# A depthwise convolution's 31 taps, done on three engines or on VectorE alone

## The diff under test

All 31 taps of each chunk are done by VectorE into the two PSUM accumulators. ScalarE's products (8 for each of the 8 chunks), GpSimd's additions of them, their buffers and semaphores go. The join at the end of a chunk adds the bias alone, so VectorE still has two closing instructions for each chunk.

```diff
 # GpSimd
-            n = 0
-            for c in range(C + 1):
-                if c < C:
-                    acc = aside[c % 2]
-                    for k in range(HELP):
-                        n += 1
-                        pool.wait_ge(prod_ready, n)
...
-                        ins.then_inc(prod_free, 1)
-                    pool.wait_ge(prod_free, n)
-                    pool.sem_inc(aside_ready, 1)
+            for c in range(2, C + 1):
                 if c == 2:
                     pool.wait_ge(conv_done, 2)
 # ScalarE, after the sigmoid of chunk c
-                act.wait_ge(*read(("a", c)))
-                for k in range(HELP):
-                    if n >= 3:
-                        act.wait_ge(prod_free, n - 2)
-                    act.activation(prod[n % 3], u[:, c, k:k + T], ACT.Copy,
-                                   scale=wdwT[:, k * C + c:k * C + c + 1]).then_inc(prod_ready, 1)
-                    n += 1
 # VectorE
                 glu(c)
                 dve.wait_ge(*read(("a", c)))
-                for k in range(HELP, KW):
+                for k in range(KW):
                     if step >= 2:
                         dve.wait_ge(conv_step, step - 1)
-                    acc = bank(6 + (k - HELP) % 2)
+                    acc = bank(6 + k % 2)
                     src = u[:, c, k:k + T]
                     w = wdwT[:, k * C + c:k * C + c + 1]
-                    if k < HELP + 2:
+                    if k < 2:
                         ins = dve.tensor_scalar(acc, src, w, None, ALU.mult)
                     else:
                         ins = dve.scalar_tensor_tensor(acc, src, w, acc, ALU.mult, ALU.add)
                     ins.then_inc(conv_step, 1)
                     step += 1
-                even, odd = 6 + (KW - 2 - HELP) % 2, 6 + (KW - 1 - HELP) % 2
-                dve.wait_ge(aside_ready, c + 1)
+                even, odd = 6 + (KW - 2) % 2, 6 + (KW - 1) % 2
                 dve.wait_ge(conv_step, step - 1)
-                dve.scalar_tensor_tensor(cv[:, c, :], bank(even), vcol("conv_b_dw", c), aside[c % 2],
-                                         ALU.add, ALU.add).then_inc(conv_step, 1)
+                dve.tensor_scalar(cv[:, c, :], bank(even), vcol("conv_b_dw", c), None, ALU.add).then_inc(conv_step, 1)
```

More of the change, by code:

```diff
@@ L56 @@
 BIG = 1.0e30
-HELP = 8
 VROWS = {}
@@ L180, in build @@
         wdwT = R5[:, 512:512 + KW * C]
-        aside = [R5[:, 1024:1536], R5[:, 1536:2048]]
-        prod = [SS[:, :, :].rearrange("p a t -> p (a t)"), AT[:, :, :].rearrange("p a t -> p (a t)"), R5[:, 0:512]]
         musum = rms
@@ L229, in build @@
         conv_done = sem("conv_done")
-        prod_ready = sem("prod_ready")
-        prod_free = sem("prod_free")
-        aside_ready = sem("aside_ready")
         pool_chain = sem("pool_chain")
```

## The program it belongs to

```python
def conformer_conv(h, w_in, b_in, w_dw, b_dw, ln_g, ln_b, w_out, b_out):
    u = h @ w_in + b_in                       # (512, 2048)
    a, gt = jnp.split(u, 2, axis=-1)
    u = a * jax.nn.sigmoid(gt)
    u = lax.conv_general_dilated(             # 31 taps, causal, each channel by itself
        u, w_dw[:, None, :], window_strides=(1,), padding=[(CONV_KERNEL - 1, 0)],
        dimension_numbers=('NWC', 'WIO', 'NWC'), feature_group_count=D_MODEL) + b_dw
    uf = u.astype(jnp.float32)
    mu = jnp.mean(uf, axis=-1, keepdims=True)
    var = jnp.mean(jnp.square(uf - mu), axis=-1, keepdims=True)
    un = ((uf - mu) * lax.rsqrt(var + EPS) * ln_g + ln_b).astype(h.dtype)
    return jax.nn.silu(un) @ w_out + b_out
```

## The kernel as it stood

| what | before |
|---|---|
| median of 3 runs | 2212.91 us (2204.26 to 2215.03) |
| the profiled execution, its own time | 2204.82 us |
| its span | 2203.1 us |
| TensorE busy | 2016.4 us (92%) |
| VectorE busy | 623.6 us (28%) |
| ScalarE busy | 346.7 us (16%) |
| GpSimd busy | 103.8 us (5%) |
| share of TensorE in the chain of waits | 85% |
| DMA, mean over the span | 217 GB/s |

### One profiled run, no edit

The page is one execution under the profiler, slowest core; times in us unless marked ns, Lnnn a source line. Parts: engine busy times, 40 slices in busy tenths (PEclk is TensorE's granted clock), DMA queues, the critical chain, the costliest instruction groups (busy, mean ns, idle before and its releaser), DMA issues.

```text
span 2203.1 us, 19134 instructions
## 1 busy us (share of the span) xinstructions
PE 2016.4 (92%) x8023; PEld 1043.1 (47%) x8023; DVE 623.6 (28%) x1096; ACT 346.7 (16%) x577; POOL 103.8 (5%) x102
## 2 busy tenths in 40 slices
PE   5999989897999999999799768998969999999995
PEld 4446534447454444443334357434455444444443
DVE  2896220314122222222211132113141222222223
ACT  2332310211111111110130020002011111111111
POOL 0464100000000000000000000000000000000000
PEclk9999999996999999999999965999979999999998
DMA  9124420110999999999422200032026999999992
GB/s 327 62 78 151 168 77 3 74 58 21 345 395 395 392 395 395 393 393 395 168 76 76 76 1 1 0 115 76 0 79 243 392 394 395 395 391 395 395 393 81
DMA packets 204463, 476.99 MB, mean 217 GB/s; under 512 B 7646, under 2 KB 8044, under 8 KB 203980
## 3 DMA queue, kind: packets, MB, share of 16 engines
q1 hardware_dynamic: 203088, 470.84, 57.3%
q0 software_dynamic: 496, 2.49, 0.3%
q10 hardware_dynamic: 780, 2.29, 0.3%
HBM read 471.39 MB, written 4.19 MB: 216 GB/s over the span
## 4 chain that ended last, share of the span: by engine, by line
PE 85%; DVE 6%; SPq 3%; ACT 2%; DMA 2%; issue 1%; ACTq 0%; DVEq 0%
PE PS L400 25%; PE PS L499 18%; PE PS L347 11%; PE PS L513 9%; PE PS L550 6%; PE PS L535 5%; SPq L801 3%; PE PS L366 2%; PE PS L647 1%; DMA ring<-in_moe_w_up 1%; PE PS L523 1%; PE PS L740 1%; DVE dg L1145 1%; DVE hT L1148 1%; PE PS L719 1%
## 5 line engine op out<-in xcount | busy, mean ns | idle before, releaser
L400 PE MATMUL PS<-hT,ring 128*128 128x512 f32 x768 | 336.4, 601 | 16.1 <-DVE hT L1148 15.1
L400 PEld LDWEIGHTS PS<-hT,ring 128*128 128x128 f32 x768 | 147.8, 193 | 203.9 <-issue 199.0
L499 PE MATMUL PS<-ring,xg 128*64 128x512 f32 x1024 | 227.7, 595 | 6.3 <-DMA ring<-in_moe_w_gate 2.8
L499 PE MATMUL PS<-ring,hT 128*64 128x512 f32 x1024 | 226.8, 595 | 4.0 <-issue 2.0
L513 PE MATMUL PS<-ring,hT 128*64 128x512 f32 x1024 | 226.8, 595 | 2.7 <-ACT hT L984 2.7
L1315 DVE TENSOR_TENSOR xT<-PS,xT 128x512 f32<-128x512 f32 x256 | 158.5, 682 | 11.7 <-PE PS L535 11.7
L499 PEld LDWEIGHTS PS<-ring,xg 128*64 128x64 f32 x1024 | 74.6, 137 | 138.7 <-issue 138.1
L499 PEld LDWEIGHTS PS<-ring,hT 128*64 128x64 f32 x1024 | 74.2, 137 | 135.4 <-issue 132.4
L513 PEld LDWEIGHTS PS<-ring,hT 128*64 128x64 f32 x1024 | 70.8, 137 | 135.2 <-issue 127.7
L1339 DVE TENSOR_TENSOR ylo<-PS,yhi 128x1024 fp32r<-128x1024 f32 x32 | 39.2, 1225 | 300.7 <-ACT yhi L989 300.7
L535 PE MATMUL PS<-onehotT,yhi 128*128 128x512 f32 x256 | 114.2, 446 | 3.9 <-DVE ylo L1339 3.6
(11 more groups left out here) (229 smaller groups left out, 1925.5 us busy)
## 6 DMA issues: line engine op xcount, KB each, us to landing
ring<-in_moe_w_gate SPq DMA_DIRECT2D x128, 1024.0 KB, 14.8
ring<-in_moe_w_up SPq DMA_DIRECT2D x128, 1024.0 KB, 14.2
ring<-in_moe_w_down SPq DMA_DIRECT2D x128, 1024.0 KB, 14.4
ring<-in_xa_w_kv SPq DMA_DIRECT2D x16, 1024.0 KB, 7.3
ring<-in_gla_w_in SPq DMA_DIRECT2D x12, 1024.0 KB, 14.6
ring<-in_conv_w_in SPq DMA_DIRECT2D x8, 1024.0 KB, 14.8
ring<-in_xa_w_q SPq DMA_DIRECT2D x8, 1024.0 KB, 6.9
ring<-in_xa_w_o SPq DMA_DIRECT2D x8, 1024.0 KB, 6.8
```

Source lines behind the costliest of these rows:

```text
L400: mm = pe.matmul(bank(b), w[:, k * 512 + m * P:k * 512 + (m + 1) * P], src[:, k, :], start=(k == 0), stop=(k == C - 1))
L499: mm = pe.matmul(PS[e * SL:(e + 1) * SL, kind * BANK:(kind + 1) * BANK], x[:, k, (2 * (p % 2) + e) * SL:(2 * (p % 2) + e + 1) * SL], ring[ ...
```

## Forecast, written ahead of the run

TensorE was taken to bound the stage, tied to VectorE by the PSUM banks with about 1 us of slack. The price of 36 us for the banks plus 1 us for clock gave 2249 us, range 2239 to 2258.

## On the chip

New time over old: 1.017, so slower.

The changed kernel takes 2248.28 us (median of 4 runs, 2238.67 to 2251.33), and the kernel before 2208.59 us (4 runs, 2204.23 to 2215.03). The ratio of their means is 1.017 (95% interval 1.0125 to 1.0214), that of the two medians 1.018: slower by 1.7 to 1.8%. In 13 further runs, made beside the experiments, the kernel before has a median of 2211.91 us (2203.20 to 2215.69); against these the difference is 36.4 us. The profiled execution of after took 2247.02 us, its span is 2245.2 us; that of before was one of the fastest, 2204.82 us.

What follows compares the result with a forecast made beforehand.

Steps and rivals of the forecast that it cites:

- 36 us of lost bank time: Convolution stage: TensorE waits for PSUM banks; third memory unit starts at 223.8 us instead of 187.8, 36 us late.
- 1 us of clock: TensorE around its stalls: a pause may lower its granted clock for a while, 1 us added.
- The spacing and its sum: VectorE's gatings: eight more taps add 5.3 us per chunk, spacing 17.30 to 22.6 us, last gating ends at 223.8 us.
- The rest of the convolution is covered: Behind the third memory unit: two units cover the convolution; TensorE reaches the total at about 265 us, VectorE ends near 246.
- a second bound: End of the stage: the convolution would outlast the memory work by 17 us; not the price, which is the banks' 36 us.
- Nothing from the engines that were spared: ScalarE and GpSimd in the convolution: what they are spared is off the path.
- The strongest counter-argument: VectorE's taps: without GpSimd's additions a tap takes 0.5 us, spacing stays 17 us, time near 2210 us; given little.
- Nothing given back: Everything after the stage, weights included, starts from TensorE's releases of the ring and moves as a block; no time returned.

## Looking back

### Why the prediction was right

The forecast was 2249 us, from 36 us of lost bank time and 1 us of clock; measured were 2248.28 us. The mechanism was right and the terms can be checked one by one. That the total fits to within 1 us is in part luck: the four runs of the changed kernel spread over 12.7 us, the difference to the kernel before is 39.7 or 36.4 us by which of its two sets of runs is taken, and the clock cost 1 us more than forecast.

**Main cause.** TensorE fills two PSUM banks for each chunk of 128 channels, in a rotation of six, and one of the two comes free only when VectorE gates that chunk, that is, multiplies what lies in the bank by the sigmoid of the other. VectorE gates the next chunk after it has ended the taps of the last. Eight more taps for each chunk put the gatings 22.57 us apart instead of 17.30 us. Before, the last one ended 1 us ahead of TensorE's need, so all of 7 x 5.27 = 36.9 us, less that 1 us, falls on TensorE. In the changed kernel it pauses five times (0.7, 8.6, 7.0, 6.2 and 5.6 us), and a gating ends each pause; the other 8 us of its delay passed in slower units between the pauses. The proof is the kernel in which ScalarE copied the a-projections out of their banks and VectorE kept all 31 taps, its gatings equally far apart: the five pauses went, the total started at 247.4 us instead of 265.6 us, and the time fell from 2248.3 to 2233.8 us.

**The spacing and its sum.** The gatings were forecast 22.6 us apart and came 22.57 us apart, for the taps still follow each other every 0.658 us. The third piece of memory work behind the projections, the last that waits for a gated bank, was to start 36 us late. Counted from the start of the projections it started 222.04 - 48.38 = 173.7 us in, against 187.7 - 50.1 = 137.6 before: 36.1 us late. With only four taps moved it came 17.6 us late and the kernel took 2235.3 us, against 2211.9 us.

**The rest of the convolution is covered.** The forecast had it end near 246 us and TensorE at the total of the LayerNorm at 265 us, that is 195.9 and 214.9 us from the start of the projections; measured were 195.4 and 217.2 us. (The changed kernel's stage began 1.7 us earlier, so the bare times, 243.8 and 265.6 us, fit the second better than they should.) So the length of the convolution did not set the time. It gives a second bound below, which the forecast put at 17 us: with the a-banks freed by ScalarE, TensorE still waited 17.8 us for the end of the convolution and the sum over it, and that kernel stayed 22 us slower than the one before. The two bounds overlap and do not add, so freeing the banks brought back only 18 us of this stage's 38. With four taps moved the convolution ended at 225.5 us, too early to delay anything, and the kernel was still 23 us slower: in its stage the banks, with the clock behind their pauses, were the whole reason.

**Nothing from the engines that were spared.** With the eight taps left out altogether, so that ScalarE and GpSimd were spared the help and VectorE had its old work, the kernel took 2211.44 us against 2211.91 us, and 21 taps took 13.92 us against 13.91 us. The strongest counter-argument, that GpSimd's additions slowed VectorE and the time would stay near 2210 us, is refuted by it. The Trainium skill ("SBUF — State Buffer", SBUF: two separate sides) says that VectorE and GpSimd lock each other out when a VectorE instruction works in a two-port mode, or has two SBUF inputs while GpSimd reads SBUF. A tap reads one tensor from SBUF and its accumulator from PSUM, so it is not of the second kind; the trace, with 13.91 us against 13.92 us, shows no lockout of either.

**Nothing given back.** The forecast saw nothing behind the stage that gives time back. The start of the output projection, counted from the start of the input projections, is a clean measure of the stage: 258.3 - 50.1 = 208.2 us before, 294.7 - 48.4 = 246.4 us after, 228.2 us with the a-banks freed by ScalarE, 228.4 us with four taps moved and 208.2 us with the taps left out. The changes by this measure, 38.2, 20.0, 20.2 and 0.0 us, stand beside 36.4, 21.9, 23.3 and -0.5 us between the medians (before: that of the 13 runs made beside the experiments). What the stage loses the kernel loses, to within 3.1 us.

**Mis-sized, by 1 us.** The loss by a lower TensorE clock after the pauses was put at 1 us, without a row. Behind the last pause TensorE took 43.52 us to the total instead of 41.35 us, 2.2 us more. The windows of the changed kernel show the granted clock around it: 0.73 of 2.4 GHz in the pause, so partly at the lower level of 1.2 GHz, 0.88 in the unit behind, 1.00 after that.

```profile
216.50:222.00 5.50, 0.00 (x0) 0.00 (x0) 5.43 (x10) 0.54 (x1) 0.69 (x1) 0.73 0.80 277
222.00:238.00 16.00, 15.96 (x34) 7.18 (x35) 16.00 (x25) 0.63 (x2) 0.58 (x1) 0.88 0.10 36
238.00:265.00 27.00, 27.00 (x127) 23.77 (x126) 5.77 (x9) 2.36 (x4) 1.26 (x1) 1.00 0.45 156
```

(Columns: window, its length, busy time and count of PE, PEld, DVE, ACT and POOL, granted clock as a share of 2.4 GHz, DMA share, GB/s.) The slow units behind the earlier pauses, 8 us together, cost nothing beyond the 36 us: TensorE waited less at the next gating for them. That is why the pauses shrink from 8.6 to 5.6 us though the gatings keep their distance.

### What to carry to other kernels

An engine that looks fully busy and an engine that ends early can still be tied to one another in between, by the buffers that one frees for the other. Before moving work onto the second, look for the instruction that releases the first one's buffer, take the spacing of that instruction, and multiply its growth by the number of spacings (7 for 8 chunks); the slack to take off is that of the last turn, and not the idle time at the end of the stage (here 1 us against 25). If such work has to be moved, let a spared engine free the buffer: one copy for each chunk on ScalarE gave 14.5 us back. Then price the next bound as well, here the length of the convolution, which kept the other 22 us.

### What the runs showed that was not expected

The spans of the two first profiles differ by 42.1 us, more than the medians. Part of it is no effect of the change. The kernel with the eight taps left out has the same first stage as the kernel before, to 0.0 us, and its profiled span is 2210.8 us against 2203.1 us. More than half of these 7.7 us lies in the linear attention of layer 1. From the start of the projection ahead of it to the start of the one behind it the kernel before takes 1376.41 - 1198.70 = 177.7 us, the one with the taps left out 182.0, the changed one 181.3, the one with the a-banks freed by ScalarE 181.4 and the one with four taps moved 185.0 us. TensorE comes there from a pause of 27.9 us, at a granted clock of 0.50, which is the lower level of 1.2 GHz. Windows of the first 80 matmuls or so behind it, before, with the taps left out, and after:

```profile
1281.50:1295.30 13.80, 13.06 (x82) 10.82 (x82) 4.33 (x9) 0.60 (x1) 0.00 (x0) 0.87 0.00 1
```

```profile
1284.30:1303.00 18.70, 17.69 (x71) 14.37 (x72) 4.03 (x8) 0.82 (x2) 0.00 (x0) 0.50 0.00 0
```

```profile
1320.60:1341.70 21.10, 20.40 (x82) 16.66 (x82) 4.75 (x9) 0.60 (x1) 0.00 (x0) 0.50 0.00 0
```

Some 82 matmuls took 13.1 us at a mean of 0.87 in the kernel before, where the clock rose after the first 3.5 us, and 20.4 us at 0.50 in the changed kernel, where it stayed low. The Trainium skill ("TensorE: Matmul & The Clock Gate", What's actually happening) has the throttled clock as the default and activity as what releases it. The rows agree with the two levels, but not with the release alone: in the changed kernel TensorE was busy for 20.4 of the 21.1 us and stayed at the lower one. Why it rose sooner in one execution than in the others was not tried. The clock goes with the spread of runs of one kernel: of the 13 runs of the kernel before, the three of 2203.2 to 2204.7 us had a mean granted clock of 0.946 or 0.947, those of 2211 to 2213 us had 0.943, and the four of 2214.9 to 2215.7 us had 0.941. That this stage makes the difference there too is likely but not shown, since those runs left no trace. It is the reason to compare stages, counted from a common start, rather than two spans.
